# The first weight unit of both attention output projections is rounded and split in quarters inside the attention's last head

## What was changed

The first unit of each output projection is no longer rounded and split by `ahead` (which now begins at unit 1 for these two) but by eight smaller instructions, four of ACT and four of DVE on 128 x 512 values each, that stand between the instructions of the attention's last head (GQA) or last unit (MLA). The first three rounded quarters are counted on a new semaphore, the fourth and the last split quarter on the old ones, so PE's wait is as before. In the GQA the first quarter also waits until all scores are done, the third until the transposes of all units but the last are.

```
@@ -558,6 +558,7 @@
         s_const = sem("constants_ready")
         s_cact = sem("c_activated")
         s_whi = sem("weights_rounded")
+        t_wq = sem("att_out_weights_quarter_rounded")
         s_wlo = sem("weights_split")
         s_whi1 = sem("third_unit_half_rounded")
         s_wlo1 = sem("third_unit_half_split")
@@ -861,6 +862,14 @@
         def weight_half(ln, h):
 
             return slice(h * ln.width // 2, (h + 1) * ln.width // 2)
+
+        def weight_quarter(ln, q):
+
+            return slice(q * ln.width // 4, (q + 1) * ln.width // 4)
+
+        OUT_OF = {"gqa": lin_of["gqa_o"], "mla": lin_of["mla_o"]}
+        QUARTER0 = {"gqa": 0, "mla": 3}
+        assert OUT_OF["gqa"].g0 % 2 == k_slot and (mla.u0 + len(mla.units)) % 2 == 0
 
         def raw_ready(eng, slot, n, it):
 
@@ -1834,6 +1843,17 @@
                     eng.activation(a.out(i, 0), ps[half(a.units[i][0]), B_OUT + (a.u0 + i) % 2, 0:2 * P], ACT.Copy).then_inc(t_yh, 1)
 
                 n = len(a.units)
+                lo = OUT_OF[kind]
+
+                def round_quarter(q):
+
+                    slot, c = lo.g0 % 2, weight_quarter(lo, q)
+                    if q == 0:
+                        raw_ready(eng, slot, lo.g0, 0)
+                        eng.wait_ge(t_s, 2 * (a.u0 + n))
+                    if q == 2:
+                        eng.wait_ge(t_pt, a.bank0[n - 1])
+                    eng.activation(w_hi[:, slot, c], raw[:, slot, c], ACT.Copy).then_inc(t_wq if q < 3 else s_whi, 1)
 
                 def head(h):
 
@@ -1854,16 +1874,23 @@
                     rounded(u1, 0)
                     rounded(u1, 1)
                     normalise(uc)
+                    if h + 1 == HEADS:
+                        round_quarter(0)
                     rounded(u1, 2)
                     if h + 1 < HEADS:
                         exponent(u0 + 3, 0)
+                    else:
+                        round_quarter(1)
                     rounded(uc, 0)
                     if h + 1 < HEADS:
                         exponent(u0 + 3, 1)
+                    else:
+                        round_quarter(2)
                     output(u1)
                     if h + 1 < HEADS:
                         normalise(u0 + 3)
                     else:
+                        round_quarter(3)
                         output(uc)
 
                 if kind == "gqa":
@@ -1881,8 +1908,13 @@
                             exponent(i + 1, b)
                         if b < a.banks(i):
                             rounded(i, b)
+                        if i == n - 1 and b == 0:
+                            round_quarter(0)
                     if i + 1 < n:
                         normalise(i + 1)
+                    if i == n:
+                        for q in range(1, 4):
+                            round_quarter(q)
                     if i > 0:
                         output(i - 1)
                     if i % 4 == 0 and i + 4 < n:
@@ -1896,7 +1928,7 @@
                     context_in(item[1])
                 elif item[0] == "lin":
                     if not preceded(j):
-                        ahead(item[1])
+                        ahead(item[1], int(item[1] in OUT_OF.values()))
                     if item[1].norm:
                         linear_then_norm(item[1])
                     elif item[1] is lq:
@@ -3740,6 +3772,18 @@
                                       ALU.subtract).then_inc(t_y, 1)
 
                 n = len(a.units)
+                lo = OUT_OF[kind]
+
+                def split_quarter(q):
+
+                    slot, c = lo.g0 % 2, weight_quarter(lo, q)
+                    if q < 3:
+                        eng.wait_ge(t_wq, QUARTER0[kind] + q + 1)
+                    else:
+                        eng.wait_ge(s_whi, lo.g0 + 1)
+                    ins = eng.tensor_tensor(w_lo[:, slot, c], raw[:, slot, c], w_hi[:, slot, c].bitcast(F32), ALU.subtract)
+                    if q == 3:
+                        ins.then_inc(s_wlo, 1)
 
                 def head(h):
 
@@ -3766,16 +3810,22 @@
                     remainder(u1, 1)
                     if h + 1 < HEADS:
                         maximum(u0 + 3, 0)
+                    else:
+                        split_quarter(0)
                     remainder(u1, 2)
                     if h + 1 < HEADS:
                         maximum(u0 + 3, 1)
                         reciprocal(u0 + 3, 0)
                         normalise(u0 + 3)
+                    else:
+                        split_quarter(1)
                     remainder(uc, 0)
                     if h + 1 < HEADS:
                         reciprocal(u0 + 3, 1)
                     else:
+                        split_quarter(2)
                         output(u1)
+                        split_quarter(3)
                         output(uc)
 
                 if kind == "gqa":
@@ -3799,10 +3849,15 @@
                         normalise(i + 1)
                     if a.banks(i) > 0:
                         remainder(i, 0)
+                    if i == n - 1:
+                        split_quarter(0)
                     if more:
                         reciprocal(i + 1, 1)
                     if a.banks(i) > 1:
                         remainder(i, 1)
+                    if i == n:
+                        for q in range(1, 4):
+                            split_quarter(q)
                     if i > 0:
                         output(i - 1)
 
```

## The computation

```
def one_block(qi):
    s = jnp.einsum('bqhgd,bkhd->bhgqk', qi, k, preferred_element_type=jnp.float32) * scale
    p = jax.nn.softmax(s, axis=-1).astype(v.dtype)
    return jnp.einsum('bhgqk,bkhe->bqhge', p, v)
...
# layer 0
y_lat = block_attention(q_lat, k_all, v_all) @ w_o
y_ctx = block_attention(q_ctx, k_ctx, v_ctx) @ w_o if need_ctx else None
# layer 1 has only y_lat
...
x = layer_norm_2(alpha * x + g_a * y_lat, ln_g[i, 0], ln_b[i, 0])
```

## Baseline

| | before |
|---|---|
| median of three runs | 4008.88 us (4006.34 to 4009.14) |
| profiled execution, its own time | 4004.3 us |
| its span | 4002.5 us |
| mean granted PE clock | 0.979 of full |
| PE busy | 3831.7 us (96%) |
| DVE busy | 2541.3 us (63%) |
| ACT busy | 1385.2 us (35%) |
| PE share of the chain that ended last | 81% |

### Profiler output for the unedited kernel

The page is one execution under the profiler, slowest core; times in us unless marked ns, Lnnn a source line. Parts: engine busy times, 40 slices in busy tenths (PEclk is TensorE's granted clock), DMA queues, the critical chain, the costliest instruction groups (busy, mean ns, idle before and its releaser), DMA issues.

```text
span 4002.5 us, 51437 instructions
## 1 busy us (share of the span) xinstructions
PE 3831.7 (96%) x20234; PEld 3224.8 (81%) x20234; DVE 2541.3 (63%) x4095; ACT 1385.2 (35%) x1994; POOL 566.5 (14%) x559
## 2 busy tenths in 40 slices
PE   8999999999999999999998989989999989999998
PEld 6888877888888888778887778878888877888886
DVE  4666676754674677778445489676665367866335
ACT  2222334322232224432132178431221235853223
POOL 1000402300120012130004200150000142113001
PEclk7999999999999999999999999989999999999999
DMA  4554212334333432125322011213322112322221
GB/s 183 194 210 163 85 64 74 137 143 172 137 148 136 176 108 75 43 95 191 135 79 86 11 28 31 80 54 126 126 106 107 57 48 63 71 77 85 95 95 63
DMA packets 71230, 415.97 MB, mean 104 GB/s; under 512 B 8928, under 2 KB 12129, under 8 KB 30049
## 3 DMA queue, kind: packets, MB, share of 16 engines
q1 hardware_dynamic: 69744, 406.63, 28.7%
q10 hardware_dynamic: 1264, 6.29, 0.4%
HBM read 391.92 MB, written 2.10 MB: 98 GB/s over the span
## 4 chain that ended last, share of the span: by engine, by line
PE 81%; DVE 14%; issue 2%; ACT 2%; POOL 2%; DMA 0%; DVEq 0%; ACTq 0%; POOLq 0%
PE ps L1934 25%; PE ps L1936 24%; PE ps L1935 24%; DVE nmax L3717 2%; PE ps L1928 1%; DVE w_lo L2751 1%; PE ps L2645 1%; POOL sq_h_lat L1056 1%; DVE gp_lo L3734 1%; DVE rstd_lat L3066 1%; DVE x_lat L3077 1%; DVE x_lat L3088 1%; DVE mp_lo L3734 1%; DVE gprob L3729 1%; DVE x_lat L3016 1%
## 5 line engine op out<-in xcount | busy, mean ns | idle before, releaser
L1934 PE MATMUL ps<-h_hi,w_lo 128*128 128x512 f32 (+2 forms) x2872 | 1096.2, 382 | 73.9 <-DVE h_lo L3096 51.9
L1936 PE MATMUL ps<-h_hi,w_hi 128*128 128x512 f32 (+2 forms) x2872 | 1073.3, 374 | 0.0
L1935 PE MATMUL ps<-h_lo,w_hi 128*128 128x512 f32 (+1 forms) x2800 | 1047.1, 374 | 0.0
L1262 ACT ACTIVATE w_hi<-raw 128x2048 fp32r<-128x2048 f32 (+3 forms) x262 | 457.8, 1748 | 1367.4 <-PE ps L1936 1329.4
L2751 DVE TENSOR_TENSOR w_lo<-raw,w_hi 128x2048 fp32r<-128x2048 f32 (+3 forms) x262 | 562.5, 2148 | 576.7 <-ACT w_hi L1262 576.4
L1934 PEld LDWEIGHTS ps<-h_hi,w_lo 128*128 128x128 f32 (+1 forms) x2872 | 548.4, 191 | 183.9 <-DVE h_lo L3096 42.2
L1936 PEld LDWEIGHTS ps<-h_hi,w_hi 128*128 128x128 f32 (+1 forms) x2872 | 548.3, 191 | 96.0
L1935 PEld LDWEIGHTS ps<-h_lo,w_hi 128*128 128x128 f32 x2800 | 535.1, 191 | 87.3 <-issue 0.5
L2837 DVE SCALAR_TENSOR_TENSOR ada_acc<-raw,c_act,ada_acc 128x256 f32<-128x256 f32 x1141 | 499.9, 483 | 16.8
L1934 PE MATMUL ps<-hid_hi,w_lo 128*128 128x512 f32 (+1 forms) x1272 | 499.6, 393 | 8.6 <-DVE w_lo L2751 6.7
L1936 PE MATMUL ps<-hid_hi,w_hi 128*128 128x512 f32 (+1 forms) x1272 | 490.4, 386 | 0.0
(11 more groups left out here) (486 smaller groups left out, 5968.5 us busy)
## 6 DMA issues: line engine op xcount, KB each, us to landing
raw<-ada SPq DMA_DIRECT2D x114, 1024.0 KB, 4.8
raw<-ffn_in SPq DMA_DIRECT2D x87, 1024.0 KB, 6.7
raw<-mlp_in SPq DMA_DIRECT2D x32, 1024.0 KB, 4.9
raw<-mlp_out SPq DMA_DIRECT2D x32, 1024.0 KB, 4.9
raw<-ffn_out SPq DMA_DIRECT2D x32, 768.0 KB, 5.1
raw<-ffn_out SPq DMA_DIRECT2D x32, 640.0 KB, 3.9
raw<-mix_p SPq DMA_DIRECT2D x14, 1024.0 KB, 4.8
raw<-mix_x SPq DMA_DIRECT2D x8, 1024.0 KB, 4.9
```

What stands on the lines that cost most here:

```text
L1262: eng.activation(w_hi[:, slot, 0:ln.width], raw[:, slot, 0:ln.width], ACT.Copy).then_inc(s_whi, 1)
L1934: eng.matmul(out, lo_w, hi_x, start=first, stop=False, skip_group_check=True)
L1935: eng.matmul(out, hi_w, lo_x, start=False, stop=False, skip_group_check=True)
L1936: return eng.matmul(out, hi_w, hi_x, start=False, stop=last, skip_group_check=True)
```

## Measured

The edit hardly moved the run time (-0.23%).

| | before | after |
|---|---|---|
| median | 4005.9 us (8 runs, 3999.92 to 4009.14) | 3995.78 us (8 runs, 3993.68 to 4004.72) |
| ratio to before | | 0.9977 (95% interval 0.9968 to 0.9985) |
| profiled execution, its span | 4002.5 us | 3994.0 us |
| mean granted PE clock | 0.979 | 0.980 |
| PE busy | 3831.7 us | 3832.4 us |

The change makes the kernel faster by 0.23%, 9.2 us by the ratio (12.8 to 6.0 at the ends of the interval; the two medians lie 10.1 us apart). Three of the eight runs of before are those shown ahead of the prediction; with five more its median is 3 us lower.

The account below looks back on a forecast made before the run. The prediction took PE to bound the kernel almost everywhere. An earlier start (7.2 us) and a held clock (4.8 us) gave 12 us, one held back for later waits, hence 3998 us, range 3994 to 4003.

Parts of the forecast that it names:

- The work fits into the holes of ACT and DVE: Attention's end: quarter splits, about 2.8 us together, mostly fit idle time, delaying the attention's last remainders by 0.2 to 0.5 us.
- The last split ends about 1 us after PE's last attention matmul, so PE starts 3.6 us earlier, twice: Start of the GQA's and MLA's projections: PE begins about 3.6 us earlier at each, 7.2 us in all.
- The clock holds over a pause of 1 us: Behind each attention: PE's granted clock was expected to stay at 1.00 instead of falling to 0.50.
- the fear that the clock falls all the same: Behind the shortened pauses: PE's clock still drops, leaving only some 7 us gained, within 0.2%; that outcome's chance 0.21.
- The clock gives back 2.8 + 2 us: First projection tiles at full clock: some 2.8 us returned at the GQA, an estimated 2 us at the MLA.
- Both terms carry to the end, less 1 us: Behind the projections nothing works to a fixed time, so 7.2 + 4.8 = 12 us carry through, one held back for later waits.
- 3998 us: Whole kernel: the predicted time after the change, range 3994 to 4003 us.
- The likeliest case: Whole kernel: faster by over 0.2%, chance 0.77.
- The strongest way to the other side: Attention's end: quarters push the remainders instead of filling holes, about 1 us more at each place, 4011 us; slower, chance 0.02.

## Afterwards

### Why the prediction was right in direction and total, and where its terms were off

The main cause is PE's shorter wait for the first weight unit: the projection starts 1.1 us after the attention's last matmul instead of 5.0, in both attentions, which is 7.8 of the 11.7 us that the traces show at these two places. The other 3.9 us are the clock: over a pause of 1.1 us PE's granted clock stays at 1.00 (2.4 GHz), after one of 5.0 us the first matmuls ran at 0.50 (1.2 GHz). That the clock is a term by itself is shown by the kernel before with 18 matmuls, whose results nothing reads, put into the pause: the projection starts as late as ever, its first tiles are as fast as in the change, and the time is 4.4 us lower (0.4 to 8.4).

- *The work fits into the holes of ACT and DVE.* Right. The forecast was a delay of 0.2 to 0.5 us for the attention's last remainders. For those of the probabilities, on which PE waits, it was 0.04 us; for the last one of the outputs it was 0.40 us, which cost PE nothing. DVE had idled 0.79 us ahead of a remainder, and a quarter of 0.69 us filled that.
- *The last split ends about 1 us after PE's last attention matmul, so PE starts 3.6 us earlier, twice.* Right but a little small: 3.89 and 3.91 us.
- *The clock holds over a pause of 1 us.* Right: 1.00 in the windows behind the pause, 15 matmuls in 3.6 us instead of 9. So the fear that the clock falls all the same, which would have left some 7 us, did not come true.
- *The clock gives back 2.8 + 2 us.* This is the term that was mis-sized: 2.30 and 1.60 us. The 2.8 us were the first tile's 11.1 us less the second's 8.25. But the first is counted from its first matmul to DVE's update and the second from update to update; the first takes 8.79 us even at full clock, so 0.5 us of the difference never was the clock's. The MLA's 2 us were scaled from that by the columns of a tile, but the slow matmuls end within the tiles, and their number isn't fixed: with the change in the GQA alone the same two tiles of the MLA took 13.91 us, with the same pause of 5.01 us for which before had 12.83. After the pause 11 matmuls of 0.63 us each (0.43 us from one to the next) came in that run, 7 in before.
- *Both terms carry to the end, less 1 us.* By the times, yes within what they resolve: 9.2 us (6.0 to 12.8) against 11.7 us at the two places. Whether the missing 2.5 us are lost elsewhere or are the spread of the runs stays open: the runs of before alone spread over 15 us. In the two traces 5.4 us are lost ahead of the GQA, in code that is the same, and the clock's record fits that: up to the GQA's first score matmul the half clock was granted for 92.2 us in before and for 105.8 us in the change, and half of the 13.6 us more, 6.8 us, is an estimate of what that can cost. With the change in the GQA alone it was 92.2 us too, and the attention began 0.4 us sooner than before, so the GQA's part doesn't cost the 5.4 us. That the MLA's part does is not excluded: the change and its variant with the weight unit in one piece both had 105.8 us and began late, by 5.4 and 7.0 us, though they lost it in different places.
- *3998 us.* Measured 3995.78. Part of the closeness is luck, as two misses work against each other: the kernel before came out 3.0 us lower over more runs, and the gain was 9.2 us by the ratio (10.1 by the medians), not the forecast 10.9. The likeliest case was a gain of over 0.2%; the measured 0.23% is that, but its interval begins at 0.15%.
- *The strongest way to the other side,* quarters that push the remainders, did not come about. What comes near it is the same work in one piece: ACT's rounding of 1.91 us pushed an output by 1.0 us, the GQA's pause grew to 3.57 us and its clock fell. That kernel keeps 6.1 of the 11.7 us.

The Trainium skill, TensorE: Matmul & The Clock Gate, section What's actually happening, names two states of the clock, 1.2 and 2.4 GHz, and says that work releases the throttle and that an idle stretch brings it back. The traces agree: 0.43 us from matmul to matmul of 512 columns at the one level, 0.23 us at the other, and nothing between for long. The same section calls the number of slow matmuls "run-variable"; the 7 and 11 of the MLA after one and the same pause agree with that.

### What to carry to other kernels

Where an engine that bounds the kernel waits for prepared weights at a stage boundary, look at the helpers' idle time in the stage before: pieces about as long as a hole cost the bounding engine 0.04 us here, the same work in one piece pushed what stood behind it by 1.0 us and ended later itself. Price such a pause with its aftermath: at these two places 5.0 us of pause cost another 1.6 to 2.7 us of half clock, one of 3.6 us cost 1.6 us, and pauses of 1.1 and 2.7 us (the latter seen once) cost none. And where single places move by a few microseconds and runs spread over 15, count from a common instruction near the place, not from the start of the trace.

### What the runs showed of the hardware that was not expected

A pause need not slow the very next matmul. With the unit in one piece, PE's timeline after the GQA's pause reads

```profile
2553.67 0.50 PE L1966 MATMUL ps<-h_hi,w_lo 128*128 128x512 f32 x1 [3.29 <-DVE w_lo L3783]
2554.01 0.39 PE L1967 MATMUL ps<-h_lo,w_hi 128*128 128x512 f32 x1
2554.24 0.53 PE L1968 MATMUL ps<-h_hi,w_hi 128*128 128x512 f32 x1
2554.57 0.63 PE L1966 MATMUL ps<-h_hi,w_lo 128*128 128x512 f32 x1
2554.99 0.63 PE L1967 MATMUL ps<-h_lo,w_hi 128*128 128x512 f32 x1
```

The first two matmuls came at full pace, 0.34 and 0.23 us to the next (0.34 and 0.24 in the change), and only then did the spacing go to 0.43 us. The granted clock of the window, 0.61, hides that it was 1.00 at first; a narrower window and the durations of single matmuls show it.

```profile
2553.60:2554.20 0.60, 0.53 (x2) 0.48 (x3) 0.54 (x3) 0.00 (x0) 0.00 (x0) 1.00 0.00 0
```

At full clock the 18 matmuls of 128x512 that filled the pause took 4.26 us in a row with 0.39 for the last, so (4.26 - 0.39) / 17 = 0.228 us each. Each had a weight load of its own. The Trainium skill, TensorE: Matmul & The Clock Gate, section "Wait — 56ns, not 53.3ns?", gives 215.7 ns from start to start for that width at full clock; this kernel's pace is 12 ns slower, and the measurement decides.
